# Moving the residual gate's multiply from the experts' output on VectorE to the combination of a token's rows

**Profile.** How to read it: one execution, slowest core, us unless ns; L and a number is a source line. 1 busy time by engine, 2 the same in 40 slices (tenths; PEclk the granted TensorE clock), 3 DMA queues, 4 the chain that set the end, 5 groups by cost and what they waited for, 6 DMA issues and landing times.

```text
span 2367.7 us, 26983 instructions
## 1 busy us (share of the span) xinstructions
PE 1963.8 (83%) x9239; PEld 1525.9 (64%) x9239; DVE 1407.1 (59%) x2569; ACT 1083.2 (46%) x1913; POOL 330.8 (14%) x309
## 2 busy tenths in 40 slices
PE   4889788898887967599968999984787486999998
PEld 2667667676666656477745677763665365878777
DVE  6445556455564563699964344544899986633564
ACT  3445444454444531477745555422665266402433
POOL 0011202112020221100111344311000021100010
PEclk7999898998989987799988999985999697968999
DMA  7334243333423330677871111214666284323221
GB/s 267 137 125 151 106 150 125 114 132 133 141 88 107 107 120 1 219 286 275 299 267 49 45 54 54 81 39 151 212 239 206 98 300 158 123 50 111 89 89 72
DMA packets 103494, 329.75 MB, mean 139 GB/s; under 512 B 24480, under 2 KB 28880, under 8 KB 102192
## 3 DMA queue, kind: packets, MB, share of 16 engines
q1 hardware_dynamic: 79504, 267.02, 33.1%
q10 hardware_dynamic: 14912, 36.48, 4.2%
q0 software_dynamic: 8944, 24.54, 3.2%
HBM read 350.71 MB, written 49.10 MB: 169 GB/s over the span
## 4 chain that ended last, share of the span: by engine, by line
PE 43%; DVE 27%; DMA 14%; ACT 8%; issue 6%; POOL 1%; ACTq 0%; SPq 0%; DVEq 0%; POOLq 0%
DMA ring<-in_w_in 7%; DVE w_low L1081 7%; PE bank L670 7%; PE bank L671 6%; PE bank L673 6%; DVE ring L1113 4%; ACT w_high L1877 4%; DVE arena L1099 3%; DMA ring<-in_w_gu 3%; PE bank L681 3%; PE bank L682 3%; PE bank L683 3%; PE bank L757 3%; PE bank L735 2%; DVE arena L1563 2%
## 5 line engine op out<-in xcount | busy, mean ns | idle before, releaser
L1081 DVE TENSOR_TENSOR w_low<-ring,w_high 128x1024 fp32r<-128x1024 f32 x438 | 528.2, 1228 | 475.9 <-ACT w_high L1877 470.8
L1877 ACT ACTIVATE w_high<-ring 128x1024 fp32r<-128x1024 f32 x438 | 450.3, 1052 | 336.0 <-DMA ring<-in_w_in 196.7
L670 PE MATMUL bank<-h_high,w_low 128*128 128x512 f32 x1088 | 480.7, 442 | 20.5 <-DVE h_low L1142 18.3
L671 PE MATMUL bank<-h_low,w_high 128*128 128x512 f32 x1088 | 437.8, 402 | 0.0
L673 PE MATMUL bank<-h_high,w_high 128*128 128x512 f32 x1088 | 437.7, 402 | 0.0
L670 PEld LDWEIGHTS bank<-h_high,w_low 128*128 128x128 f32 x1088 | 213.4, 196 | 100.7 <-issue 39.3
L671 PEld LDWEIGHTS bank<-h_low,w_high 128*128 128x128 f32 x1088 | 213.8, 197 | 56.6 <-issue 17.1
L673 PEld LDWEIGHTS bank<-h_high,w_high 128*128 128x128 f32 x1088 | 212.5, 195 | 48.3
L681 PE MATMUL bank<-w_high,rows_low 128*128 128x512 f32 x368 | 163.5, 444 | 91.2 <-DVE w_low L1081 67.2
L681 PEld LDWEIGHTS bank<-w_high,rows_low 128*128 128x128 f32 x368 | 73.6, 200 | 134.9 <-DVE w_low L1081 91.9
L683 PE MATMUL bank<-w_high,rows_high 128*128 128x512 f32 x368 | 152.3, 414 | 0.0
(11 more groups left out here) (278 smaller groups left out, 3135.5 us busy)
## 6 DMA issues: line engine op xcount, KB each, us to landing
ring<-in_w_gu SPq DMA_DIRECT2D x184, 512.0 KB
ring<-in_w_in SPq DMA_DIRECT2D x128, 512.0 KB
ring<-in_w_ada SPq DMA_DIRECT2D x96, 512.0 KB
ring<-in_w_dn SPq DMA_DIRECT2D x92, 512.0 KB
y_early<-arena ACTq DMA_DIRECT2D x34, 512.0 KB, 4.6
window_rows<-h_slots SPq DMA_DIRECT2D x32, 512.0 KB, 5.5
ring<-in_w_out SPq DMA_DIRECT2D x24, 512.0 KB
h_slots<-in_zeros SPq DMA_DIRECT2D x23, 512.0 KB, 5.7
```

What stands on the lines that cost most here:

```text
L670: te.matmul(o, low[:, k, :], m_high, start=start and n == 0, stop=False)
L671: te.matmul(o, high[:, k, :], m_low, start=False, stop=False)
L1081: ve.tensor_tensor(w_low[:, s % SPLITS, :], ring_tile(*SPLIT[s]), w_high[:, s % SPLITS, :].bitcast(F32), sub).then_inc(*M.inc("w_low", s))
L1877: se.activation(w_high[:, s % SPLITS, :], ring_tile(*SPLIT[s]), ACT.Copy).then_inc(*M.inc("w_high", s))
```

**Timings so far.**

| | before |
|---|---|
| time, median of 3 | 2367.24 us (2365.52 to 2367.9) |
| profiled execution: its own time | 2369.35 us |
| profiled execution: span of the records | 2367.7 us |
| PE (TensorE) busy | 1963.8 us, 83% |
| DVE (VectorE) busy | 1407.1 us, 59% |
| ACT (ScalarE) busy | 1083.2 us, 46% |
| POOL (GpSimd) busy | 330.8 us, 14% |
| mean granted TensorE clock | 0.892 of full speed |
| moved by DMA | 329.75 MB, mean 139 GB/s |

**Reference program.**

```python
def hierarchical_moe(h, wg_r, bg_r, we_r, be_r, w_gate, w_up, w_down):
    ...
    top_v, top_i = lax.top_k(e_sel, TOP_K_IN_GROUP)
    top_w = jax.nn.softmax(top_v, axis=-1) * g_w
    ...
    hid = jax.nn.silu(jnp.einsum('nd,edf->nef', t, w_gate)) * jnp.einsum('nd,edf->nef', t, w_up)
    y = jnp.einsum('nef,efd->nd', hid * gates[..., None].astype(hid.dtype), w_down)

def first_block(...):
    ...
        x = x + g_m * y
        hf = rmsnorm(x, norm_ffn[i]) * (1 + sc_f) + sh_f
        x = x + g_f * hierarchical_moe(hf, ...)
```

**Modification.** ScalarE copies the two banks of down to `y_rows` with the same waits that VectorE's multiply had, so that the stored rows are not multiplied by the gate. VectorE combines a token's two rows as second x w2 + first, multiplies that by w1 and by the gate's row in one instruction, and adds the result to `x` in a third. Since w1 now multiplies the sum of both, w2 stays the bare ratio of the two weights, and one small multiplication is gone from `gate_weights`.

```diff
--- before.py
+++ after.py
@@ -1150,11 +1150,11 @@
                 for b in range(TB):
                     ve.wait_ge(*M.at(f"chosen{b}_loaded", layer))
                     ve.wait_ge(*M.at(f"late{b}_loaded", layer))
-                    for n in range(2):
-                        if n:
-                            ve.wait_ge(*M.at("half_chosen", layer, b))
-                        ve.scalar_tensor_tensor(x[:, b, :], chosen_rows[n][b], one["w2" if n else "w1"][:, b:b + 1], x[:, b, :],
-                                                mul, add).then_inc(*M.inc("x_whole" if n else "half_chosen", layer, b))
+                    both = chosen_rows[0][b]
+                    c(ve.scalar_tensor_tensor, both, chosen_rows[1][b], one["w2"][:, b:b + 1], both, mul, add)
+                    c(ve.scalar_tensor_tensor, both, both, one["w1"][:, b:b + 1], mod_rows[:, 3, :], mul, mul)
+                    after_last()
+                    ve.tensor_tensor(x[:, b, :], x[:, b, :], both, add).then_inc(*M.inc("x_whole", layer, b))
                 if layer == 1:
                     ve.wait_ge(*M.at("taps_stored"))
                 for k in range(KT):
@@ -1530,7 +1530,6 @@
                     ve.tensor_scalar(one["w1"], one["w2"], 1.0, None, add).then_inc(*step())
                     c(ve.reciprocal, one["w1"], one["w1"])
                     c(ve.tensor_tensor, one["w1"], one["w1"], one["gw"], mul)
-                    c(ve.tensor_tensor, one["w2"], one["w2"], one["w1"], mul)
                     after_last()
 
                 def window_low(v):
@@ -1553,15 +1552,6 @@
                     ve.tensor_tensor(hid_low[v % 2][:, :, :].rearrange("p i n -> p (i n)"), o[:, 0:256],
                                      hid_high[v % 2][:, :, :].bitcast(F32).rearrange("p i n -> p (i n)"),
                                      sub).then_inc(*M.drain("hidden", layer, v))
-
-                def keep(v):
-
-                    if v > 1:
-                        ve.wait_ge(*M.at(f"y{v % 2}_kept", layer, v - 2))
-                    for n in range(2):
-                        ve.wait_ge(*M.full("down", layer, v, n))
-                        ve.tensor_tensor(y_rows[v % 2][:, SEQ * n:SEQ * n + SEQ], bank_for("down", layer, v, n)[:, :],
-                                         mod_rows[:, 3, SEQ * n:SEQ * n + SEQ], mul).then_inc(*M.drain("down", layer, v, n))
 
                 project_out(layer, normed_rows, between)
                 router_half(TB - 1)
@@ -1581,12 +1571,10 @@
                     if v + 1 < WINDOWS:
                         window_low(v + 1)
                     if v:
-                        keep(v - 1)
                         begin_unit(f"w_dn{layer}", 2 * v - 1, 3)
                     hidden_low(v)
                     beside(2 * v)
                     beside(2 * v + 1)
-                keep(WINDOWS - 1)
 
 
 
@@ -2171,6 +2159,15 @@
                     se.activation(hid_high[v % 2][:, :, :].rearrange("p i n -> p (i n)"),
                                   bank_for("hidden", layer, v)[:, 0:256], ACT.Copy).then_inc(*M.inc("hid_high", layer, v))
 
+                def take_down(v):
+
+                    if v > 1:
+                        se.wait_ge(*M.at(f"y{v % 2}_kept", layer, v - 2))
+                    for n in range(2):
+                        se.wait_ge(*M.full("down", layer, v, n))
+                        se.activation(y_rows[v % 2][:, SEQ * n:SEQ * n + SEQ], bank_for("down", layer, v, n)[:, :],
+                                      ACT.Copy).then_inc(*M.drain("down", layer, v, n))
+
                 def keep(v):
                     se.wait_ge(*M.drained("down", layer, v, 0))
                     se.wait_ge(*M.drained("down", layer, v, 1))
@@ -2196,11 +2193,13 @@
                         window_high(v + 1)
                     if v:
                         begin_unit(f"w_dn{layer}", 2 * v - 1, 3)
+                        take_down(v - 1)
                     hidden_high(v)
                     if v:
                         keep(v - 1)
                     beside(2 * v)
                     beside(2 * v + 1)
+                take_down(WINDOWS - 1)
                 keep(WINDOWS - 1)
 
             def evacuate_taps():
```

**Forecast.** VectorE was taken as near its limit in both expert stages, with TensorE's 9.7 us per window next in the first. 2367.2 - 10 - 15 + 8 = 2350 us; predicted 2351 us, range 2336 to 2368 us.

**Outcome.** The edit hardly moved the run time (-0.39%).

| | before | after |
|---|---|---|
| median | 2366.38 us (2353.97 to 2380.97, 20 runs) | 2356.51 us (2347.24 to 2364.24, 20 runs) |
| ratio | 1 | 0.9961, 95% interval 0.9946 to 0.9976 |
| span of the profiled execution | 2367.7 us | 2359.8 us |
| PE (TensorE) busy | 1963.8 us | 1954.0 us |
| DVE (VectorE) busy | 1407.1 us | 1364.9 us |

The account below looks back on a forecast made before the run.

Parts of the forecast that it names:

- The first stage gives 10 us: First expert stage: relieving VectorE gains at most 20 us over 23 windows; half, 10 us, was taken because of weight loads.
- the room between: First stage: from the present window of 10.5 us to TensorE's 9.7 us, at most 0.87 us x 23 windows = 20 us.
- The prediction's strongest way to the other side: Loads and TensorE hold the first stage, copies delay weight splits, stages give only 4 us, longer ends make 2371 us; slower 0.11.
- ScalarE does not pay all of the copies, because its wait for VectorE's multiply goes: First stage: copies cost 1.18 us per window, but a 1.7 us wait goes; ScalarE comes to about 8.6 us.
- The second stage gives 15 us: Second expert stage: VectorE can give 23 x 1.36 = 31 us; half of that, 15 us, was taken as gain.
- The longer combination costs 8 us: Ends of both expert stages: an addition of about 1.2 us per token block, four blocks about 4 us, 8 us in both.

**Why the prediction was right in its direction and too large in its size.**

The prediction forecast 16 us of gain (2367 to 2351 us), from two gains and one loss: 10 us in the first expert stage, 15 us in the second, 8 us lost at the ends (the three make 17 us, or 2350 us). Measured were 9 to 10 us (2366.38 to 2356.51 us, ratio 0.9961, interval 0.9946 to 0.9976), inside its range of 2336 to 2368 us, which was wide enough to hold an unchanged time as well. One of its two gains did not exist.

The main cause of the measured outcome: two reads of PSUM per window (the two banks that hold the output of down) left VectorE. In the second stage, where VectorE was busy 181 of 200 us and the DMA engines 60% of the time, its relief shortened the stage from 313.8 to 297.8 us. In the first stage, which the weight loads held, it was worth nothing. A third pass over each token block at the ends gave about 6 us back. With the move alone, and the gate left out of the combination, the kernel took 0.9925 of the time before (0.9899 to 0.9951), and with the longer combination alone 1.0027 (1.0005 to 1.0049).

1. **"The first stage gives 10 us" missed; it gave nothing.** Its length from the first to the last store was 234.5 us before and 236.6 us after, and with the move made only in that stage the kernel took 0.999 (0.9966 to 1.0014) and the stage 234.7 us. The prediction took VectorE for the limit and TensorE's busy time, 9.7 us per window of 10.5, for the next one, and halved the room between for the loads. But the loads were the limit already. With half of each expert weight unit loaded and VectorE's multiply kept, the stage took 219.5 us, 15.0 us less, though VectorE had as much to do; with the move on top it took 206.9 us, 12.6 us less again. With whole loads the move took nothing off. Nor was TensorE's busy time a floor: 206.9 us from the first to the last of 23 stores is 9.4 us per window, and TensorE did the same work in it. The prediction's strongest way to the other side named these loads, but gave them too small a weight.

2. **"ScalarE does not pay all of the copies, because its wait for VectorE's multiply goes" held, and bought nothing in the first stage.** The wait of 37 us is gone. ScalarE waits 28.5 us for gate and up weights instead of 18.4, and VectorE 45 us for ScalarE instead of 15. With ScalarE copying 16 of the 512 columns, 181 ns a copy instead of 595, the stage still took 235.2 us, so the price of the copies is not the reason.

3. **"The second stage gives 15 us" held: 16.0 us by the two profiles, 13 to 16 us by all profiles with whole loads and full copies.** That the size came out is in part luck: 31 us could be taken off VectorE there, and the prediction took half of it without a reason, as it did of the room in the first stage, where the half was wrong. With half loads the move was worth 18.0 us there, so the loads hid little of it. The profile of the kernel before had a sign of the difference: DMA engines busy 60% of the time there, 81% in the first. It was not a sure sign, since half loads shortened the second stage too, by 13.2 us with the multiply on VectorE.

4. **"The longer combination costs 8 us" held in kind and was slightly smaller.** From VectorE's first pass to ScalarE's last scaling the two ends grew by 3.5 and 3.2 us, 6.7 us in all, and with the combination alone changed the kernel took 1.0027, about 6.4 us (1 to 12 us by its interval). Four more additions of 1.22 us are 4.9 us at each end; part of that fell into time in which VectorE had waited between token blocks for gathered rows, 1.4 us at the first end and 1.6 us at the second.

The two profiled spans differ by -7.9 us, and this is where. The stages, from the first to the last store, give +2.1 and -16.0 us. The ends, from the last store to the last scaled block, give +4.0 and +4.2 us. The stretches that the change does not touch (ahead of the first stage, between the stages, behind the second end) give -4.2, +2.7 and -0.7 us. So one stretch of one profile is good to a few us only, and what rests on less than that is the runs' ratios.

How full the loads run is seen in five-microsecond slices of the first stage, 1000 to 1200 us: busy tenths of the DMA engines, and GB/s. First the busy tenths before, then both after:

```profile
DMA  5888498499399489769699949959939959999994
```

```profile
DMA  3994895798489499759859939959948968999995
GB/s 120 339 330 165 274 333 235 218 327 296 129 273 360 191 303 326 308 168 311 364 170 345 370 143 258 406 196 333 320 196 251 337 255 250 355 389 399 360 414 238
```

The mean of 80% is made of stretches at eight or nine tenths and of gaps: ten slices before and eleven after stand at five tenths or less. The move left that pattern as it was. The likely reading, argued and not shown, is that in a gap all ring slots are full and wait to be split (the queue that issues these loads waited for VectorE's splits in 127 of the 200 us before and in 125 after), and in a burst the splits wait for the loads. By the half loads, a mean below 100% was no sign of room here. The Trainium skill, page "DMA: Bandwidth & Descriptors", section Specifications, names a ceiling of 435 GB/s for the fabric; the highest slice here has 414 GB/s, which stays below it.

What stays open is, first, whether the loads are slow for want of DMA rate or of ring slots: both get easier with half the bytes. Second, the part of TensorE's clock. In the first stage its mean granted clock was 0.99 and 0.98 in the two kernels with whole loads in which VectorE multiplied there (the kernel before, and the one with the longer combination alone), and 0.95 to 0.97 in the four others with whole loads; with half loads it was 0.99 either way. A mean of 0.95 is the upper of its two levels, 2.4 GHz, with short stretches at the lower, 1.2 GHz. What had changed in TensorE's work is that its longest wait for the split rows had grown from 2.3 to 3.4 us. The lower clock goes with the move under whole loads, and may be part of why nothing was gained. Its price can be bounded by TensorE's own rows: in the changed kernel the matmuls of gate and up with the high part of the rows took 413 and 409 ns instead of 392, 5.5 us over 288 of them in 200 us. With the move alone they took 403 and 404 ns, 3.3 us, and the stage was as long. TensorE also stood idle longer than before, 21.6 of 200 us instead of 16.6, which speaks against it as the limit. But no run parts the clock from the loads.

**What to carry to other kernels.**

An engine that is busy 92% of a stage need not be its limit: here the transfers that feed the same ring, busy 81% of the time in bursts, were, and moving work off the engine changed only which wait was written down. Before pricing such a relief, look at the DMA share of that stage; the same edit was worth 16 us where it was 60% and nothing where it was 81%. The share is a sign and no proof: a kernel with half the bytes per load shows what the loads hide. Work moved out of a loop into an exposed end is paid there nearly in full, pass by pass.

**What the hardware showed that was not expected.**

In the first stage of the kernel before, VectorE and TensorE were each busy 92% of the time and the DMA engines 81%, and it was the loads that held it. Halving the bytes saved 15.0 us with the multiply on VectorE (234.5 to 219.5) and 29.3 us with the copies on ScalarE (236.2 to 206.9), while the move saved 12.6 us with half loads and nothing with whole ones. A second, smaller thing: a VectorE pass with two operands and a per-token scalar took 1284 ns for 128x1024, a plain addition of the same width 1224 ns. By the Trainium skill, page "VectorE: DVE Perf Modes", section on the TRN2 errata, the fp32 addition would take an estimated 1224 ns, which the trace bears out.
